# One expert block moves ahead of two output-weight blocks in the issue order of a two-block model on one Trainium2 core

**Profiler page.** The page is one execution under the profiler, slowest core; times in us unless marked ns, Lnnn a source line. Parts: engine busy times, 40 slices in busy tenths (PEclk is TensorE's granted clock), DMA queues, the critical chain, the costliest instruction groups (busy, mean ns, idle before and its releaser), DMA issues.

```text
span 1264.0 us, 15694 instructions
## 1 busy us (share of the span) xinstructions
PE 1112.4 (88%) x6251; PEld 830.6 (66%) x6251; DVE 680.5 (54%) x1155; ACT 425.1 (34%) x1007; POOL 244.4 (19%) x225
## 2 busy tenths in 40 slices
PE   6899999999898755576779999999898999999987
PEld 5799765677676411131257897886677788788666
DVE  4895957333783400010063556677786255667875
ACT  4658542233653300000065413304325430321432
POOL 0000031330410100000032123142452113224240
PEclk9999999999899888888889999999999999999999
DMA  8333334687519999999983444253322535334310
GB/s 279 135 133 134 134 100 162 242 301 264 204 67 358 389 422 421 421 422 420 412 185 135 155 164 167 100 200 134 134 74 89 197 104 200 137 127 154 120 67 34
DMA packets 94683, 255.83 MB, mean 202 GB/s; under 512 B 9873, under 2 KB 16322, under 8 KB 82322
## 3 DMA queue, kind: packets, MB, share of 16 engines
q1 hardware_dynamic: 90844, 251.18, 54.1%
q0 software_dynamic: 1152, 3.06, 1.0%
q10 hardware_dynamic: 2614, 0.59, 0.2%
HBM read 251.96 MB, written 2.59 MB: 201 GB/s over the span
## 4 chain that ended last, share of the span: by engine, by line
PE 57%; DVE 18%; DMA 15%; ACT 6%; issue 2%; SPq 2%; POOL 1%; ACTq 0%; DVEq 0%; POOLq 0%
PE bank L793 53%; DMA ring<-in_w_gate_dram 6%; DVE ring_r L2213 4%; PE bank L802 3%; DVE acc L2336 3%; DMA ring<-in_w_down_dram 2%; DMA ring<-in_w_up_dram 2%; DMA bias<-in_w_up_dram 2%; SPq L713 2%; ACT L1677 1%; DMA ring<-in_w_out_dram 1%; ACT ring L1677 1%; DMA ring<-in_w_ada_dram 1%; DVE ring L2349 1%; ACT qkT L1677 1%
## 5 line engine op out<-in xcount | busy, mean ns | idle before, releaser
L3041 POOL CAST w_hi_r<-ring 128x1024 fp32r<-128x1024 f32 x136 | 152.1, 1147 | 623.5 <-DMA ring<-in_w_in_dram 253.0
L2213 DVE TENSOR_TENSOR ring_r<-ring,w_hi_r 128x1024 fp32r<-128x1024 f32 x136 | 185.0, 1390 | 51.7 <-POOL w_hi_r L3041 51.7
L793 PE MATMUL bank<-ring_r,xT_hi 128*128 128x512 f32 (+2 forms) x448 | 171.8, 383 | 0.0
L793 PE MATMUL bank<-w_hi_r,xT_hi 128*128 128x512 f32 (+1 forms) x368 | 147.8, 402 | 6.1 <-DVE xT_r L2218 2.8
L793 PE MATMUL bank<-w_hi_r,xT_r 128*128 128x512 f32 (+1 forms) x368 | 141.6, 385 | 0.0
L2336 DVE SCALAR_TENSOR_TENSOR acc<-raw,cols,acc 128x256 f32<-128x256 f32 x216 | 86.9, 481 | 17.9 <-ACT acc L1677 17.7
L793 PEld LDWEIGHTS bank<-ring_r,xT_hi 128*128 128x128 f32 x448 | 85.1, 190 | 14.3
L793 PE MATMUL bank<-ring,xsT 128*32 128x512 f32 x320 | 73.4, 750 | 22.1 <-DMA ring<-in_w_gate_dram 6.7
L793 PEld LDWEIGHTS bank<-w_hi_r,xT_hi 128*128 128x128 f32 x368 | 69.4, 189 | 31.4 <-issue 9.3
L793 PE MATMUL bank<-xT,ring 128*128 128x256 f32 x384 | 85.1, 382 | 0.0
L793 PEld LDWEIGHTS bank<-xT,ring 128*128 128x128 f32 x384 | 73.2, 192 | 10.5 <-issue 0.6
(11 more groups left out here) (410 smaller groups left out, 2264.8 us busy)
## 6 DMA issues: line engine op xcount, KB each, us to landing
ring<-in_w_in_dram SPq DMA_DIRECT2D x38, 2048.0 KB, 7.9
ring<-in_w_ada_dram SPq DMA_DIRECT2D x12, 2048.0 KB, 9.1
ring<-in_w_gate_dram SPq DMA_DIRECT2D x24, 1024.0 KB, 20.8
ring<-in_w_down_dram SPq DMA_DIRECT2D x20, 1024.0 KB, 26.5
ring<-in_w_out_dram SPq DMA_DIRECT2D x8, 2048.0 KB, 8.1
ring<-in_w_up_dram SPq DMA_DIRECT2D x16, 1024.0 KB, 26.1
bias<-in_w_up_dram SPq DMA_DIRECT2D x6, 1024.0 KB, 24.9
ring<-in_w_in_dram SPq DMA_DIRECT2D x4, 1024.0 KB, 12.6
```

The source lines that it names most:

```text
L793: return release(nc.tensor.matmul(o, lhsT, rhs, start=start, stop=stop))
L2213: tt(lo, raw_, hi.bitcast(F32), ALU.subtract).then_inc(lo_done.sem, lo_done.one("piece"))
L3041: nc.gpsimd.tensor_copy(hi, raw_).then_inc(hi_done.sem, hi_done.one("piece"))
```

**Starting point.**

| | before |
|---|---|
| time, median of 3 runs | 1265.15 us (1264.58 to 1266.05) |
| the profiled execution: its span | 1264.0 us |
| TensorE busy | 1112.4 us (88%) |
| VectorE busy | 680.5 us (54%) |
| ScalarE busy | 425.1 us (34%) |
| HBM read | 251.96 MB |
| chain of waits: PE, DVE, DMA | 57%, 18%, 15% of the span |

**Reference program.**

```python
def first_block(x, ...):
    h = x
    for layer in range(DEPTH):
        h = h + hybrid_mixer(rms_norm(h, norm1_w[layer]), w_in[layer], ..., w_out[layer])
        h = h + expert_choice_ffn(rms_norm(h, norm2_w[layer]), w_router[layer], w_gate[layer],
                                  w_up[layer], w_down[layer])
    return rms_norm(h, final_norm_w)

# the end of hybrid_mixer: two halves of the 2048 rows of w_out
    mixed = jnp.concatenate([o_gdn, y], axis=-1).astype(n.dtype)
    return jnp.einsum('blm,md->bld', mixed, w_out)

def expert_choice_ffn(n, w_router, w_gate, w_up, w_down):
    ...
    xs = jax.vmap(lambda hb, ib: hb[ib])(n, idx)
    a = jnp.einsum('becd,edf->becf', xs, w_gate)
    u = jnp.einsum('becd,edf->becf', xs, w_up)
    y = jnp.einsum('becf,efd->becd', jax.nn.silu(a) * u, w_down) * vals[..., None].astype(n.dtype)
    ...
```

**Modification.** The third expert block (`n1 + 2`) is issued before the third and fourth output blocks (`n_out + 2`, `n_out + 3`) instead of behind them. Its wait for `mix_ssd` moves with it in SyncE's program, so that wait now stands ahead of those two issues.

```diff
-            issue_order = list(range(n_out + 2)) + [n1, n1 + 1] + list(range(n_out + 2, n1)) + list(range(n1 + 2, len(plan)))
+            issue_order = list(range(n_out + 2)) + [n1, n1 + 1, n1 + 2] + list(range(n_out + 2, n1)) + list(range(n1 + 3, len(plan)))
```

**Estimate beforehand.** Bound between 365 and 405 us by TensorE's output-block products and the fourth block's landing, then by the router and the experts' full DMA queue. 2 us of lateness less a few tenths of slack gave 1.5 us: 1266.6 us, between 1264.7 and 1269.0.

**Outcome.** New time over old: 1.0020, so close to no change.

| | before | after |
|---|---|---|
| median of 20 runs each, on the same chip | 1265.05 us (1262.30 to 1270.60) | 1267.58 us (1265.30 to 1271.97) |
| ratio after to before | | 1.0020, 95% interval 1.0012 to 1.0029 |
| the profiled execution: its span | 1264.0 us | 1265.0 us |

The kernel became 2.53 us slower, 0.20%; the interval reaches from 1.5 to 3.7 us. The two profiled executions differ by 1.0 us only, because single executions scatter by several us; what the change did is therefore read where it acts, with times counted from one event that both traces share.

The account below looks back on a forecast made before the run.

Parts of the forecast that it names:

- the border of 0.2%: Whole kernel: chances given were faster by over 0.2% 0.06, within 0.2% 0.70, slower by over 0.2% 0.24.
- hardly held up by the wait for VectorE: SyncE's issues: the wait's condition is met at about 364.9 us, about one microsecond before the third output block's issue at 365.93.
- the third output block lands some 4 us later: DMA queue: 2.1 MB moves first, 5.0 us at 422 GB/s, less a head start of about one microsecond.
- TensorE's first product with it is 2 us late: Third output block: after two splits, TensorE's first product at about 380.8 us, where it was free at about 378.8.
- a few tenths of it are slack ahead of the product with the fourth block: Ahead of TensorE's product at 390.64 us, which waited for the fourth block's landing: a few tenths of the 2 us absorbed.
- the strongest way to a faster kernel: Fourth output block lands about 2 us sooner and earlier expert data lets the queue run ahead: about 1262.5 us.
- nothing comes back behind 379 us: Fifth and sixth expert blocks still wait for output blocks' places; transfers saved behind 379 us only leave the queue idle earlier.
- the later start reached the end of the expert stage: Experts: with the DMA queue full at 422 GB/s, a later start should reach the end undiminished.

**Why the prediction had the direction right and the size 1.0 us short.**

The main cause of the slowdown is that the third of the four blocks of the mixer's output weights waits in the DMA queue behind the 2 MB of the third expert block, so that TensorE runs dry. The output block landed 11.9 us after its issue, for 8.1 before; TensorE stood still for 1.75 us where it had not paused at all; and its first product with the fourth output block came 1.90 us later. (Times are counted from one event just ahead of the third output block's issue, ScalarE's last split of the second one.) The landing goes with what is ahead in the queue: 7.6 to 8.1 us in three traces with no expert data ahead, 9.6 us with half of the expert block ahead, 11.8 to 12.0 us in four traces with the whole. With the expert block issued behind the third output block but still ahead of the fourth, TensorE's wait was gone and the product with the fourth block came at its old time (24.82 us from the event, for 24.87). That kernel took 1.0005 of the time before (0.9993 to 1.0017); the trace decides here, since this interval alone would still hold the 1.9 us.

The forecast was 1266.6 us, 1.5 us above the kernel before. The measured 2.53 us has an interval from 1.5 to 3.7 us, so the forecast lies at its lower end, and the result lies at the border of 0.2% that the forecast gave a chance of 0.70 not to be passed.

Point by point:

- That SyncE, which issues the transfers, is hardly held up by the wait for VectorE that moved with the expert block: right. With that wait alone put ahead of the third output block the kernel took 1264.92 us, ratio 0.9997 (0.9986 to 1.0008).
- That the third output block lands some 4 us later: right, 11.9 us behind its issue for 8.1. But the forecast added the 4 us to the time at which ScalarE took the block up, and that was 0.55 us behind its landing (8.65 and 8.1 us from the issue). ScalarE took it up 3.23 us later.
- That TensorE's first product with it is 2 us late: right in size, though by two errors that cancelled. The block came at 12.04 us from the event instead of the 12.7 that the forecast implied (378.5 - 365.77), and TensorE had been free 0.4 us sooner than assumed: the old first product began at 378.37 us, not at 378.8. Measured: 14.50 us from the event for 12.60, 1.90 us later.
- That a few tenths of it are slack ahead of the product with the fourth block, 0.5 us in the sum: wrong, and the step that failed. TensorE had next to no time to spare there. The small product ahead and the first product with the fourth block started 1.09 us apart before (389.55 and 390.64 us) and 0.95 us apart after (390.94 and 391.89 us), so only about 0.14 us of TensorE's lateness could be absorbed there. Of the 1.90 us nearly all came out: 1.90 us by the chain of waits, 1.83 us by the product's own start. The fourth block moved as well. The forecast left its issue at about 378.8 us, when the second block has been read; but in this kernel's program that reading is reported by TensorE's next product, the first with the third block, and the issue came 0.03 us behind that product's end before and after (378.79 and 380.19 us). So a late third block holds the fourth back as well: it was taken up 24.22 us from the event instead of 22.49. Of the four traces with the third block late, TensorE came last in three and the fourth block in one, where TensorE waited 0.23 us for it.
- That the fourth block would land 2 us sooner without the expert block behind it, the strongest way to a faster kernel: it landed in about 9.2 us (380.19 to 389.41) for 9.46, with 2 MB of expert data issued behind it instead of 4 MB, and in 9.5 and 9.6 us in two more traces. Those 2 MB behind it had taken next to nothing from it.
- That nothing comes back behind 379 us: right. Between 391 and 405 us the queue moved 227 GB/s for 362 and idled for part of it, since the fifth and sixth expert blocks wait for the places of the third and fourth output blocks. At the experts it ran at 423 GB/s for 422, so the later start reached the end of the expert stage.

Slack is real at the third block itself, only smaller than the lateness: with half of the expert block ahead, it was taken up 1.02 us later, the product with the fourth block came 0.04 us later, and the kernel took 1264.97 us, ratio 0.9990 (0.9979 to 1.0002).

The sum had no term for TensorE's clock, and the traces show that something is added to the lateness there. The gather of tokens behind the router and the experts' first products end 75.6 to 76.3 us from the event in the four traces with the third block late, 72.7 to 73.0 us in the four others: 2.6 to 3.6 us later. In one trace the addition is the clock that fell behind the idle gap (48 products in 12.89 us instead of 11.32). In the three others the clock rose later in the gather: eight of its products took 2.9 to 3.0 us, for 2.1 to 2.4 us with the third block in time, and the granted clock between 4 and 6 us behind the gather's start was 0.61 to 0.64, for 0.91 to 1.00.

What stays open is whether the late block brings that later rise about, or the chance of single executions: it is seen in three traces of four, and the medians can hardly resolve the 0.6 us between 1.90 and 2.53. With seven products put into the gap the clock did not fall behind it in the one trace taken, but the later rise was there and the kernel still took 1.0023 of the time before (1.0015 to 1.0032), so neither share is shown.

**What to carry to other kernels.**

On one queue an early prefetch is not free: it is paid by whatever is issued next, so look for the first transfer behind it that an engine is about to need, and put the prefetch behind that one. Before counting on slack, look whether the engine that comes late has idle time of its own ahead of the point in question; a wait for a transfer that ends there gives none if the engine is busy until nearly the same moment. Look also at which instruction reports that a buffer has been read; if it is the next one on the engine, a late block delays its successor's transfer too. And ask when the moved transfer is needed: here TensorE's first product with the block moved ahead came 65 us after its issue (429.35 and 364.38 us).

**What the runs showed of the hardware.**

In one execution TensorE's granted clock fell after an idle gap of 1.94 us between dense products: the two stretches of 2 us behind it show a mean of 0.57 each, with the products there 0.43 us apart, nearly twice the spacing of 0.23 us that they have at 1.00, the level of 2.4 GHz, so they ran at 1.2 GHz. After gaps of 1.75 and 1.77 us in two other executions of the same kernel it stayed at 1.00. That the gap brought the fall about is not shown by this. The Trainium skill, "TensorE: Matmul & The Clock Gate", section "Part 1: The HAM clock gate", says that the same kernel can show different numbers of slow products from run to run; the traces agree, with nine or ten slow products behind this gap in one execution and none in the two others.
